# Layer 0's sample rows moved into the loop over the prompt pairs, and an earlier inverse on VectorE

### Which function is being tuned?

```python
def gqa_sparse_attend(q, kv_sel, valid):          # 12 heads of 64, 4 key heads
    s = jnp.einsum('btngd,btknd->btngk', qg, kv_sel[:, :, :, 0]) * ATTN_SCALE
    s = jnp.where(valid[:, :, None, None, :], s, -jnp.inf)
    pr = jax.nn.softmax(s, axis=-1)
    return jnp.einsum('btngk,btknd->btngd', pr, kv_sel[:, :, :, 1])
def mem_attention(q, mem_kv):                     # 4 heads, 256 memory tokens
    s = jnp.einsum('bthd,bmhd->bhtm', q, mem_kv[:, :, 0]) * ATTN_SCALE
    return jnp.einsum('bhtm,bmhd->bthd', jax.nn.softmax(s, axis=-1), mem_kv[:, :, 1])
# layer 0
op, mqp, kvp, ikp = mixer_a_prompt(hp @ w_in_a[j])
os_, mqs, kvs, iks = mixer_a_sample(hs @ w_in_a[j], cache_kv_a[j], cache_kidx_a[j], page_table)
yp = yp + jnp.concatenate([op, mem_attention(mqp, mkv_p)], axis=-1) @ w_out
ys = ys + jnp.concatenate([os_, mem_attention(mqs, cache_mem_kv[i])], axis=-1) @ w_out
```

### What was edited?

The sample attention of layer 0 leaves `sample_rows` and is done in steps inside the loop over the pairs, at fixed pairs (`ROWS_AT`, `VALUES_AFTER`). The rows are laid out over all 128 partitions, four samples side by side in groups of 32 columns of TensorE, the even samples first and the odd ones added to the same banks of PSUM. The scores of the pairs with up to 256 keys use one place in PSUM instead of two, since the rows use the other. The ring's slots of layer 0 are assigned by a table, all pages are loaded by SP, the page numbers of five samples are kept, the weights' first chunk is split inside the loop, and the probabilities are scaled after the values. Behind the loop stay eight transposes, the copies into the outputs and their split, which the first output product now waits for tile by tile. VectorE takes the inverse of a pair's sums ahead of the next mask and the search steps. Layer 1 keeps the old code. The diff is cut.

```diff
+    placed_in = [0, 1, 0, 1, 2, 3, 4, 5, 0, 1, 2, 3, 4, 5, 0, 1, 2, 3, 4, 0, 1, 2]
     for what, kind, layer in (("key", "idx", 0), ("key", "mem", 0), ("key", "a", 0), ("value", "mem", 0),
                               ("value", "a", 0), ("key", "mem", 1), ("key", "b", 1), ("value", "mem", 1),
                               ("value", "b", 1)):
         per = ITEMS[kind][0]
-        for first in range(0, NSAMP, per):
+        for first in (0, 2, 4, 6, 1, 3, 5, 7) if kind == "a" else range(0, NSAMP, per):
             r = len(items)
-            slot = r if kind == "idx" else (r - 2) % SLOTS
+            slot = placed_in[r] if layer == 0 else (r - 2) % SLOTS
...
+        qa = qblk[:, 0:512]
+        arow, mrow = work, tu[:, 0, 0:MEM]
+        arowt = qblk[:, 512:1536].rearrange("p (i r) -> p i r", r=P)
+        mrowt = tu[:, 1, 0:256].rearrange("p (i r) -> p i r", r=P)
+        arown = grp[0:NSAMP, :]
+        rows_out = work[:, 0:1024].rearrange("p (n c) -> p n c", c=256)
...
+                one = u < len(pairs[0]) and q["cols"] <= 256
+                q.update(u=u, s_at=[h * 1024 if wide else (0 if one else (u % 2) * 1024) + h * 512 for h in range(2)],
                          p_at=[(u % 2) * 1536 + h * 768 if wide else (u % 3) * 1024 + h * 512 for h in range(2)],
-                         s_range=(0, 2048) if wide else ((u % 2) * 1024, (u % 2) * 1024 + 1024),
+                         s_range=(0, 2048) if wide else (0, 1024) if one else
...
+        ROWS_AT = {0: "first", 3: "turn_mem", 6: "even", 13: "odd", 16: "turn", 18: "turn_new"}
+        VALUES_AFTER = {20: ("mem", 0), 21: ("mem", 1), 23: ("a", 0), 30: ("a", 1)}
...
+                if q["u"] == FIRST_WIDE:
+                    pe.wait_ge(rows_copied, 3)
...
+                    if u in VALUES_AFTER:
+                        rows_weigh(o_at + 2 * P, *VALUES_AFTER[u])
...
+                    if n == 0 and layer == 0 and k in ROWS_AT:
+                        rows_step(ROWS_AT[k])
...
+            def rows_step(what):
+
+                scored, turned = psf[:, 1024:2048], psf[:, 1536:1792]
+                if what == "first":
+                    pe.wait_ge(q_placed, Q_PLACED["a"])
+                    for odd in range(2):
+                        for p in range(2):
+                            for g in range(4):
+                                at = p * 256 + (2 * g + odd) * 32
+                                pe.matmul(psf[32 * g:32 * g + 32, 1024:1024 + NSAMP], qa[:, at:at + 32],
+                                          a_tiles[12 + p][:, SEQ:T], start=(odd == 0 and p == 0),
+                                          stop=(odd == 1 and p == 1))
+                    for n, it in enumerate(items_of("mem", "key", 0)):
+                        pe.wait_ge(r_loaded[it["slot"]], it["loaded"])
+                        for p in range(2):
+                            for g in range(4):
+                                q_at, k_at = (p * NSAMP + it["first"] + g) * 32, (2 * g + p) * MEM
+                                mm = pe.matmul(psf[32 * g:32 * g + 32, 1536:1536 + MEM], qmem[:, q_at:q_at + 32],
+                                               slot(it["slot"])[:, k_at:k_at + MEM], start=(n == 0 and p == 0),
+                                               stop=(n == 1 and p == 1))
+                        mm.then_inc(r_used, 1)
+                elif what in ("even", "odd"):
+                    four = items_of("a", "key", 0)[0:4] if what == "even" else items_of("a", "key", 0)[4:8]
+                    pe.wait_ge(rows_copied, 1)
+                    for it in four:
+                        pe.wait_ge(r_loaded[it["slot"]], it["loaded"])
+                    for p in range(2):
+                        for j in range(2):
+                            for g, it in enumerate(four):
+                                at = p * 256 + it["first"] * 32
+                                paged = slot(it["slot"]).rearrange("q (g p c) -> q g p c", g=NPAGE, p=2)
+                                mm = pe.matmul(psf[32 * g:32 * g + 32, 1024 + 512 * j:1536 + 512 * j], qa[:, at:at + 32],
+                                               paged[:, 4 * j:4 * j + 4, p, :], start=(what == "even" and p == 0),
+                                               stop=(p == 1), skip_group_check=True)
+                                if p == 1 and j == 1:
+                                    mm.then_inc(r_used, 1)
+                elif what == "turn_mem":
+                    pe.wait_ge(rows_exp, 1)
+                    for i in range(2):
+                        mm = pe.transpose(turned[:, i * P:(i + 1) * P], mrow[:, i * P:(i + 1) * P], ident[:, :])
+                    mm.then_inc(rows_turned, 1)
+                elif what == "turn":
+                    pe.wait_ge(rows_exp, 2)
+                    for i in range(NPAGE):
+                        mm = pe.transpose(scored[:, i * P:(i + 1) * P], arow[:, i * P:(i + 1) * P], ident[:, :])
+                    mm.then_inc(rows_turned, 1)
+                else:
+                    pe.wait_ge(rows_copied, 2)
+                    pe.transpose(scored[0:NSAMP, 0:P], arow[:, PAST:COLS_A], ident[:, :]).then_inc(rows_turned, 1)
+
+            def rows_weigh(at, kind, n):
+
+                if kind == "mem":
+                    it = items_of("mem", "value", 0)[n]
+                    pe.wait_ge(rows_copied, 1)
+                    pe.wait_ge(r_loaded[it["slot"]], it["loaded"])
+                    for i in range(2):
+                        for g in range(4):
+                            v_at = (2 * g + i) * 256
+                            mm = pe.matmul(psf[32 * g:32 * g + 32, at:at + 256], mrowt[:, i, 32 * g:32 * g + 32],
+                                           slot(it["slot"])[:, v_at:v_at + 256], start=(i == 0), stop=(i == 1))
+                    mm.then_inc(r_used, 1)
+                else:
+                    four = items_of("a", "value", 0)[4 * n:4 * n + 4]
+                    pe.wait_ge(rows_copied, 3)
+                    for it in four:
+                        pe.wait_ge(r_loaded[it["slot"]], it["loaded"])
+                    for g in range(4):
+                        pe.matmul(psf[32 * g:32 * g + 32, at:at + 256], arown[:, 32 * g:32 * g + 32], a_vs[:, :], start=True,
+                                  stop=False)
+                    for i in range(NPAGE):
+                        for g, it in enumerate(four):
+                            mm = pe.matmul(psf[32 * g:32 * g + 32, at:at + 256], arowt[:, i, 32 * g:32 * g + 32],
+                                           slot(it["slot"])[:, i * 256:(i + 1) * 256], start=False, stop=(i == NPAGE - 1))
+                            if i == NPAGE - 1:
+                                mm.then_inc(r_used, 1)
+
+            def rows_finish():
+
+                for n in range(4):
+                    for p in range(2):
+                        at = 1024 * (1 - n // 2) + 512 * p + 240 * (n % 2)
+                        mm = pe.transpose(psf[:, at:at + P], rows_out[:, n, p * P:(p + 1) * P], ident[:, :])
+                mm.then_inc(rows_back, 1)
...
                     copy_turned(q)
+                    if us[0]["u"] == 0:
+                        rows_step(k)
                     if ahead == 1 and k + 1 < len(us):
                         exponent(us[k + 1])
+
+            def rows_step(k):
+                if k == 2:
+                    act.wait_ge(rows_masked, 1)
+                    act.activation(mrow[:, :], mrow[:, :], ACT.Exp, bias=rs[:, 2:3], scale=SCALE, accum_out=rs[:, 3:4])\
+                       .then_inc(rows_exp, 1)
+                elif k == 4:
+                    act.wait_ge(rows_turned, 1)
+                    act.activation(mrowt, psf[:, 1536:1792].rearrange("p (i r) -> p i r", r=P), ACT.Copy)\
+                       .then_inc(rows_copied, 1)
+                elif k == 15:
+                    act.wait_ge(rows_masked, 2)
+                    act.activation(arow[:, :], arow[:, :], ACT.Exp, bias=rs[:, 6:7], scale=SCALE, accum_out=rs[:, 7:8])\
+                       .then_inc(rows_exp, 1)
+                elif k == 17:
+                    act.wait_ge(rows_turned, 2)
+                    act.activation(arowt[:, 0:4, :], ps[:, 2, :].rearrange("p (i r) -> p i r", r=P), ACT.Copy)
+                    act.activation(arowt[:, 4:8, :], ps[:, 3, :].rearrange("p (i r) -> p i r", r=P), ACT.Copy)\
+                       .then_inc(rows_copied, 1)
+                elif k == 19:
+                    act.wait_ge(rows_turned, 3)
+                    act.activation(arown[:, :], ps[0:NSAMP, 2, 0:P], ACT.Copy).then_inc(rows_copied, 1)
+                elif k == 28:
+                    weight_head(0, 0)
...
+                    if u in VALUES_AFTER:
+                        kind, n = VALUES_AFTER[u]
+                        dve.wait_ge(rows_turned, 3)
+                        dve.wait_ge(rows_inverse, 2)
+                        inv = rs[:, 8:9] if kind == "mem" else rs[:, 9:10]
```

(180 more changed lines are left out.)

49 lines of the change are left out of this document (25 added, 24 removed).

### What does the profiler show before the change?

The page is one execution under the profiler, slowest core; times in us unless marked ns, Lnnn a source line. Parts: engine busy times, 40 slices in busy tenths (PEclk is TensorE's granted clock), DMA queues, the critical chain, the costliest instruction groups (busy, mean ns, idle before and its releaser), DMA issues.

```text
span 2309.2 us, 43183 instructions
## 1 busy us (share of the span) xinstructions
PE 2193.3 (95%) x17517; PEld 2047.3 (89%) x17517; DVE 1016.8 (44%) x1445; ACT 706.3 (31%) x879; POOL 335.5 (15%) x301
## 2 busy tenths in 40 slices
PE   6999999989679899999999999999997899999997
PEld 6999999959445499999999999999995569999997
DVE  7433334558982253333345333335533244333334
ACT  5332223321343133322234332224224323322222
POOL 2110011314231011100111110011512111100111
PEclk9999999989779999999999999999999999999998
DMA  6224423213303532233234223324234132223222
GB/s 228 102 89 151 148 92 116 93 40 137 95 1 128 165 110 96 82 137 132 84 111 174 91 96 125 117 70 156 95 105 168 40 104 84 91 82 100 91 75 71
DMA packets 60068, 246.58 MB, mean 107 GB/s; under 512 B 8642, under 2 KB 30538, under 8 KB 42930
## 3 DMA queue, kind: packets, MB, share of 16 engines
q1 hardware_dynamic: 52322, 207.07, 26.7%
q10 hardware_dynamic: 7632, 37.92, 4.6%
HBM read 234.67 MB, written 34.80 MB: 117 GB/s over the span
## 4 chain that ended last, share of the span: by engine, by line
PE 86%; DVE 5%; issue 4%; ACT 2%; POOL 1%; ACTq 1%; DMA 1%; SPq 0%; DVEq 0%; POOLq 0%
PE ps L541 76%; PE ps L749 1%; PE ps L913 1%; PE ps L851 1%; POOL tg L1874 1%; PE ps L768 1%; DVE wl L1272 1%; PE ps L728 1%; PE ps L736 1%; PE ps L856 1%; DVE xl L1285 1%; ACT wh L990 1%; DVE a_sc L1696 1%; ACT pbuf L1129 0%; PE ps L820 0%
## 5 line engine op out<-in xcount | busy, mean ns | idle before, releaser
L541 PE MATMUL ps<-xh,wh 128*128 128x260 f32 x3296 | 666.4, 283 | 3.1 <-DVE tk L1707 1.6
L541 PE MATMUL ps<-xh,wl 128*128 128x260 f32 x3296 | 665.2, 283 | 0.0
L541 PE MATMUL ps<-xl,wh 128*128 128x260 f32 x3296 | 664.4, 283 | 0.0
L1272 DVE TENSOR_TENSOR wl<-raw,wh 128x2048 fp32r<-128x2048 f32 x181 | 420.9, 2326 | 360.4 <-ACT wh L990 360.4
L541 PEld LDWEIGHTS ps<-xh,wh 128*128 128x128 f32 x3296 | 509.6, 189 | 4.0 <-DVE tk L1707 1.7
L541 PEld LDWEIGHTS ps<-xh,wl 128*128 128x128 f32 x3296 | 509.3, 189 | 0.0
L541 PEld LDWEIGHTS ps<-xl,wh 128*128 128x128 f32 x3296 | 508.1, 189 | 0.0
L990 ACT ACTIVATE wh<-raw 128x2048 fp32r<-128x2048 f32 x181 | 344.8, 1906 | 354.4 <-PE ps L541 298.2
L541 PE MATMUL ps<-acth,wh 128*128 128x260 f32 x1600 | 323.4, 283 | 6.9 <-ACT acth L1233 4.3
L541 PE MATMUL ps<-actl,wh 128*128 128x260 f32 x1600 | 323.4, 283 | 0.0
L541 PE MATMUL ps<-acth,wl 128*128 128x260 f32 x1600 | 322.5, 283 | 0.0
(11 more groups left out here) (235 smaller groups left out, 1747.1 us busy)
## 6 DMA issues: line engine op xcount, KB each, us to landing
raw<-in_w_ffn_in SPq DMA_DIRECT2D x88, 1024.0 KB, 4.9
raw<-in_w_ffn_out SPq DMA_DIRECT2D x32, 768.0 KB, 4.3
raw<-in_w_ffn_out SPq DMA_DIRECT2D x32, 640.0 KB, 3.9
raw<-in_w_in_b SPq DMA_DIRECT2D x10, 1024.0 KB, 5.0
raw<-in_w_in_a SPq DMA_DIRECT2D x9, 1024.0 KB, 4.9
out_state<-in_state ACTq DMA_DIRECT2D x8, 1022.0 KB, 6.2
ring_w<-in_kpool SPq DMA_DIRECT2D x40, 128.0 KB, 2.1
raw<-in_w_mem SPq DMA_DIRECT2D x4, 1024.0 KB, 7.2
```

The source lines that it names most:

```text
L541: mm = pe.matmul(o, w(kt), moving, start=(kt == 0 and i == 0), stop=(kt == nk - 1 and i == 2))
L1272: dve.tensor_tensor(wl[:, n % 2, :], raw[:, n % 2, :], wh[:, n % 2, :].bitcast(F32), ALU.subtract)\
```

### How long did it take before?

| | |
|---|---|
| median of 3 runs | 2313.43 us (2312.22 to 2314.48) |
| profiled execution | 2310.98 us, span 2309.2 us |
| PE busy | 2193.3 us (95%), 17517 instructions |
| DVE busy | 1016.8 us (44%), 1445 instructions |
| ACT busy | 706.3 us (31%) |
| POOL busy | 335.5 us (15%) |
| chain that ended last, PE's share | 86% |
| mean granted clock | 0.972 |

### What did the forecast say?

VectorE was taken to bound the loop from 590 to 669 us, with TensorE busy 43.1 of 45 us after; minus 89.4, plus 9, 3, 6, 12, 3, minus 2 gives about minus 58, from 2313.4 to 2255 us (2238 to 2279).

### What happened to the run time?

Faster: a run takes 2.9% less time than it did.

The kernel after takes 2245.69 us (median of 4 runs, 2244.45 to 2252.05), the kernel before on the same chip 2313.95 us (4 runs, 2312.22 to 2315.49): ratio 0.9711, interval 0.9691 to 0.9731. The change takes off 68 us. The profiled span fell from 2309.2 to 2242.8 us, by 66.4 us.

What follows compares the result with a forecast made beforehand.

Steps and rivals of the forecast that it cites:

- four groups of 32 columns do too: Sample rows' products: four groups of 32 columns should overlap on TensorE, as two half-width column groups do in the loop.
- 20 us of the rows' work on TensorE: Sample rows' products moved into the loop: with overlapping column groups about 20 us of TensorE work is left.
- Behind the loop: After the last pair: transposes 2 us, small copies 3, first split 1.3, first product paced by splits 2; some 8 to 9 us.
- The part bound by VectorE: Loop from 590 to 669 us: keys mostly hide in TensorE's idle time; masks add 3 us, held-up pairs 6 us.
- new masks: Loop from 590 to 669 us: VectorE gains 3 us of masks.
- pairs held up: Loop from 590 to 669 us: 6 us allowed for pairs waiting behind a block of key products.
- The part bound by TensorE: Loop from 669 to 714 us: turns and weighted values lengthen it by about 12 us, late pages by 3 us.
- late pages: Loop from 669 to 714 us: pages that come late add 3 us.
- The earlier inverse of a pair's sums: VectorE's inverse taken earlier in the loop: gives back 2 us at most, where VectorE hardly waits.
- The case on the other side: Loop: groups don't overlap, some 74 us of products at low clock, pairs stall, 2325 us; slower by over 0.2%: chance 0.03.

### Why was the prediction right, and where its terms were off?

The forecast was 2255 us with a range of 2238 to 2279 us; 2245.7 us was measured. It said that the stage behind the loop, where the sample rows' attention was done, would vanish, and that its products would come back in the loop over the pairs at a fraction of their cost, most of the fraction hidden. That is what happened. In the traces the output product starts 65.9 us earlier, and the whole span is 66.4 us shorter.

**The main cause has two halves, and both are needed.** The old stage between the last stored pair and the output product took 89.4 us; 5.6 us are left, and the loop grew by 17.9 us. With the new steps of the rows all put behind the loop the kernel took 2326.1 us, 12 us more than before, although TensorE was busy 45.6 us less than before: cheap products alone bring nothing there, since TensorE was busy only 33.8 of 104 us and the chain ran through SP's reading of page numbers and the issue and landing of pages. (Part of these waits belongs to the blocks of four samples, which must be complete before a block starts; cheap products for one sample after another were not tried.) With the steps in the loop but the four column groups ordered one after another it took 2281.5 us: 36 of the 68 us are lost. So the place in the loop carries the gain by hiding pages and products, and the side by side order keeps the products small enough to fit. The two don't add; neither is a share of the sum by itself. The change also lets SP alone issue the pages, keeps page numbers, scales after the values and splits the weights' first chunk earlier; no run has these by themselves, and their share is not shown.

**Four column groups overlap.** The step from "two half-width groups share the array" to "four groups of 32 columns do too" held: 64 records of 256 columns took 3.6 us side by side and 16 records 3.57 us in long runs of one group, a factor of 3.9. The forecast counted 20 us of the rows' work on TensorE; the trace shows 23 us of products (3.9 for the first step, 3.6 and 5.0 for the two key blocks, 10.4 for the values) and 3 us of turns. Part of the excess is the clock: the first step and the second key block ran at granted clocks of 0.57 and 0.70. The Trainium skill, TensorE: Matmul & The Clock Gate, "Measured speedup vs the span model", gives 2.38 times for three column tiles of 32 columns and has no figure for four alone; this case measures 3.9 times for four.

**The terms, one by one.**
- Behind the loop: forecast 8 to 9 us, measured 5.6 us. The transposes took 1.1 us instead of 2, and the 2 us for a first product paced by the splits were nothing: the output products before the next norm take 53.4 us in both traces. In both, the first records after the pause run at 0.43 us for two where they later run at 0.24 us, and no wait for a split shows between them.
- The part bound by VectorE: forecast 3 us for the new masks and 6 us for pairs held up. TensorE resumes for good at 675.9 us instead of 670.2 us, 5.7 us later in all. VectorE's first mask behind the search starts 3.3 us later, at 672.7 instead of 669.3 us: that is close to the 3 us of the new masks. The other 2.4 us stand against the 6 us for pairs held up, and they have another cause than the one forecast: TensorE stands still until ScalarE has copied a small column out of the place that the next scores need. With that copy one pair earlier the wait was gone and the output product started 3.3 us earlier in the trace, 2.3 us of it from this step; the timed runs (2244.3 us, scatter 8 us) don't settle its size. By this count the key products, side by side, held up next to nothing; TensorE's granted clock of 0.86 instead of 0.74 in the first stretch, which shortened the pairs' own products, was not in the forecast. Ordered one after another the key products did hold up the pairs: they grew by 10.3 us and the stretch by 10.6 us.
- The part bound by TensorE: forecast 12 us of products and 3 us for late pages; it grew from 44.0 to 56.2 us, by 12.2 us. The values took 2 x 1.0 and 2 x 4.2 us, the last pages cost 1.4 us, the term for late pages being twice too large.
- The earlier inverse of a pair's sums: forecast 2 us at most. Alone on the kernel before it gave 1.8 us (ratio 0.999, interval 0.998 to 0.9999); put back in its old place in the kernel after it cost 2 us, within the scatter. It took 12 us off TensorE's waits for the diagonals (6 us of other waits came instead) and hardly moved the time, since VectorE was busy 67 of the 72 us of this stretch.

Added up: 5.6 + 5.7 + 12.2 = 23.5 us come back where the forecast had 31, which is the 7.5 us by which the trace beats the forecast of 58. All three sums were forecast too high, so the forecast is not right by errors that cancel among them, but the count of 20 us for the rows' work was too low, and more of it was hidden than allowed for. The largest error is the 6 us for pairs held up.

**The case on the other side** (2325 us, groups that don't overlap, stalls and late pages) was too dark. Ordered one after another the groups still left the kernel 33 us faster than before, though the keys and the memory products kept some overlap in that order: even then most of the stage's page traffic is hidden. But its mechanism was the right one to fear: with the key blocks 10.3 us longer the pairs came 10.6 us later, in a stretch that TensorE doesn't bound.

### What carries over to other kernels?

Before moving a stage into a loop that another engine bounds, ask of both its products and its transfers how much fits into the idle time, and see whether both must move: here cheaper products in blocks of four samples, without the earlier pages, gave nothing. Small outputs of independent problems belong side by side in the columns of TensorE, and the loop must go round the groups, not stay long in one. A single resource that a hidden stage holds in a loop (here a place in PSUM) should be released as early as its data allow, not behind the next pair's work; here that was worth some 2 us in a trace, which the times don't confirm. And the busy time that an engine sheds is no measure of a gain: 45.6 us less of it came with 12 us more time.

### What did the runs show of the hardware?

- Short runs of one column group still overlap with the next group. Two products in a row in the same group (memory values, 16 records) took 1.02 us, the same as round robin; four in a row made the key block 8.9 instead of 3.6 us, where no overlap at all would be 32 x 0.47 = 15 us by the old stage's records; nine in a row overlapped nowhere (3.57 us for 16 records of 256 columns).
- Reading page numbers costs the issuing engine as much as issuing. With all steps behind the loop SP took 3.8 us for the eight pages of 128 KB of a sample whose numbers it kept, and 8.5 to 8.9 us where it read eight numbers before.
- A stretch in which TensorE has more to do can have shorter products. With the rows' keys moved in, 36 turns of the pairs took 304 instead of 370 ns each, at a granted clock of 0.86 instead of 0.74 in that stretch.
- With all steps behind the loop TensorE was busy a third of the stage and its granted clock was 0.66 there. The last value block, after a wait of 24 us, took 6.4 us for 64 records instead of 3.6 us; the granted clock of its stretch was 0.59, mostly the level of 1.2 GHz.
